# A decoder step on eight cores: x in four transfers, the first weight chunk in four quarters, ScalarE's table loaded on one column, squares behind four tiles

### What is the reference?

```python
def rms_norm(x, g):
    xf = x.astype(jnp.float32)
    y = xf * lax.rsqrt(jnp.mean(xf * xf, axis=-1, keepdims=True) + EPS)
    return (y * g.astype(jnp.float32)).astype(x.dtype)

def sgu_mixer(h, w_in, ln_g, ln_b, w_s, b_s, w_out):
    z = jax.nn.gelu(h @ w_in)
    u, v = jnp.split(z, 2, axis=-1)
    v = layer_norm(v, ln_g, ln_b)
    ...
```

### What was edited?

x comes in four transfers (tiles 0, 1, 2-3, 4-7), and the first weight chunk in four quarters of 512 columns, each with its own semaphore, issued in turn with x; the second half of x is now issued behind chunk 1, not ahead of it. Each quarter is rounded and subtracted by itself, and TensorE waits for quarters. ScalarE does a one-column Identity before it waits for data. The squares of tiles 0 to 3 follow all four tiles and quarters, those of tiles 4 to 7 follow the split of chunk 1; GpSimd makes its copies of four tiles ahead of the four sums. `row_stats` and its place are as before.

```diff
+X_PARTS = ((0, 1), (1, 2), (2, 4), (4, 8))
...
-            sp.dma_start(x[:, 0:4, :], x_in[:, 0:4, :]).then_inc(x_ld, 16)
+            def x_load(i):
+                k = slice(*X_PARTS[i])
+                sp.dma_start(x[:, k, :], x_in[:, k, :]).then_inc(x_parts[i], 16)
+
+            def first_load(i):
+                c = slice(512 * i, 512 * i + 512)
+                sp.dma_start(raw[:, 0, c], stream[0, :, c]).then_inc(first_in[i] if i < 3 else w_in[0], 16)
+
             sp.dma_start(gains[:, :, :], gains_in).then_inc(gain_ld, 16)
-            load(0)
-            sp.dma_start(x[:, 4:8, :], x_in[:, 4:8, :]).then_inc(x_ld2, 16)
-            for q in range(1, RAW):
-                load(q)
+            x_load(0)
+            first_load(0)
+            x_load(1)
+            first_load(1)
+            x_load(2)
+            first_load(2)
+            first_load(3)
+            load(1)
+            x_load(3)
+            load(2)
             sp.dma_start(wsr[:, :, :], ws_in).then_inc(ws_ld, 16)
             sp.dma_start(wmask[:, :], wmask_in).then_inc(ws_ld, 16)
             load(RAW)
...
             def v_chunk(q):
 
                 b, half = q // 2, q % 2
-                weights_ready(q)
+                if q:
+                    weights_ready(q)
                 order = [(kk, t) for kk in range(4) for t in (0, 1)] + [(kk, 2) for kk in range(4)] if half == 0 else \
                     [(kk, t) for t in V_ENDS for kk in range(4)]
                 for kk, t in order:
                     k, bank = 4 * half + kk, (3 * b + t) % 6
+                    if q == 0 and t == 0:
+                        if kk < 3:
+                            pe.wait_ge(first_lo, kk + 1)
+                        else:
+                            weights_ready(0)
                     if b == 0 and t == 0:
                         pe.wait_ge(h_lo, k + 1)
                     if b == 0 and t == 2:
...
 
         @block.scalar
         def _(act):
+            def first_split_hi(i):
+                c = slice(512 * i, 512 * i + 512)
+                act.wait_ge(first_in[i] if i < 3 else w_in[0], 16)
+                act.activation(wh[:, 0, c], raw[:, 0, c], ACT.Copy).then_inc(first_hi if i < 3 else w_hi, 1)
+
             act.wait_ge(consts, 1)
+            act.activation(table_set[:, :], eps[:, :], ACT.Identity)
             act.wait_ge(gain_ld, 16)
-            for m in range(KD):
-                if m in (0, 4):
-                    act.wait_ge((x_ld, x_ld2)[m // 4], 16)
+            for m in range(4):
+                if m < 3:
+                    act.wait_ge(x_parts[m], 16)
                 norm_hi(act, 0, m)
+                first_split_hi(m)
+            for m in range(4):
                 norm_square(act, 0, m)
-                if m in (1, 4, 7):
-                    split_hi(act, m // 3)
+            act.wait_ge(x_parts[3], 16)
+            for m in range(4, KD):
+                norm_hi(act, 0, m)
+                if m == 5:
+                    split_hi(act, 1)
+            for m in range(4, KD):
+                norm_square(act, 0, m)
+            split_hi(act, 2)
 
             def tok_root():
 
...
 
         @block.vector
         def _(dve):
-            for m in range(KD):
+            def first_split_lo(i):
+                c = slice(512 * i, 512 * i + 512)
+                if i < 3:
+                    dve.wait_ge(first_hi, i + 1)
+                else:
+                    dve.wait_ge(w_hi, 1)
+                dve.tensor_tensor(wl[:, 0, c], raw[:, 0, c], wh[:, 0, c].bitcast(f32),
+                                  sub).then_inc(first_lo if i < 3 else w_lo, 1)
+
+            for m in range(4):
                 norm_lo(dve, 0, m)
-                if m in (1, 4, 7):
-                    split_lo(dve, m // 3)
+                first_split_lo(m)
+            for m in range(4, KD):
+                norm_lo(dve, 0, m)
+                if m == 5:
+                    split_lo(dve, 1)
+            split_lo(dve, 2)
             norm_recip(dve, 0)
             dve.wait_ge(root_tok, 1)
             dve.reciprocal(rtok[:, :], rtok[:, :]).then_inc(rstd_tok, 1)
...
             pool.memset(ones[:, :], 1.0).then_inc(consts, 1)
             pool.memset(v[:, 2, :], 0.0).then_inc(consts, 1)
             for m in range(KD):
-                norm_sum(pool, 0, m)
                 pool.wait_ge(h_lo, m + 1)
                 pool.tensor_copy(x_end(m).rearrange("p (a n) -> p a n", a=2), xs[:, m, :, N - TW[2]:N]).then_inc(ends_in, 1)
+                if m == 3:
+                    for i in range(4):
+                        norm_sum(pool, 0, i)
+            for m in range(4, KD):
+                norm_sum(pool, 0, m)
             pool.wait_ge(ws_ld, 32)
             pool.tensor_tensor(wsr[:, :, :], wsr[:, :, :],
                                wmask[:, :].unsqueeze(1).to_broadcast([128, GROUPS, WIN + NL]), mult).then_inc(ws_masked, 1)
```

More of the change, by code:

```diff
@@ L192, in step_program @@
         eps = sb("eps", [128, 1])
+        table_set = sb("table_set", [128, 1])
         gains = sb("gains", [128, 4, KD])
@@ L278, in step_program @@
         w_in = [sem(f"w_in{i}") for i in range(RAW + EXTRA)]
-        x_ld, gain_ld, ws_ld, bs_ld, table_ld, conv_ld, attn_ld = (
-            sem(n) for n in ("x_ld", "gain_ld", "ws_ld", "bs_ld", "table_ld", "conv_ld", "attn_ld"))
+        gain_ld, ws_ld, bs_ld, table_ld, conv_ld, attn_ld = (
+            sem(n) for n in ("gain_ld", "ws_ld", "bs_ld", "table_ld", "conv_ld", "attn_ld"))
         ln_ld = [sem("ln_ld0"), sem("ln_ld1")]
-        x_ld2 = sem("x_ld2")
+        x_parts = [sem(f"x_part{i}") for i in range(len(X_PARTS))]
+        first_in = [sem(f"first_in{i}") for i in range(3)]
+        first_hi, first_lo = sem("first_hi"), sem("first_lo")
         w_hi, w_lo = sem("w_hi"), sem("w_lo")
```

### Where does the old version spend its time?

How to read it: one execution, slowest core, us unless ns; L and a number is a source line. 1 busy time by engine, 2 the same in 40 slices (tenths; PEclk the granted TensorE clock), 3 DMA queues, 4 the chain that set the end, 5 groups by cost and what they waited for, 6 DMA issues and landing times.

```text
span 644.2 us, 10687 instructions; the slowest of 8 cores (629.5 to 644.2 us)
## 1 busy us (share of the span) xinstructions
PE 619.7 (96%) x4362; PEld 593.5 (92%) x4362; DVE 422.8 (66%) x653; ACT 287.8 (45%) x425; POOL 146.3 (23%) x194
## 2 busy tenths in 40 slices
PE   1999999998999999999999999999999899999998
PEld 1888899998999999999999999999758899999998
DVE  3645499998566488888888564534661489999200
ACT  5545462443354356555555444320421676664100
POOL 4600057661123011111110022221210243333000
PEclk9989997998989988888888888899767799999889
DMA  8984527553344245354444435366302588777770
GB/s 257 247 301 163 192 83 172 156 148 138 128 180 149 86 176 190 139 195 140 188 145 183 177 152 195 133 196 174 122 1 86 194 268 278 275 267 268 237 255 14
DMA packets 20593, 113.50 MB, mean 176 GB/s; under 512 B 2712, under 2 KB 6680, under 8 KB 7608
## 3 DMA queue, kind: packets, MB, share of 16 engines
q1 hardware_dynamic: 20544, 112.82, 52.6%
HBM read 111.43 MB, written 1.63 MB: 176 GB/s over the span
## 4 chain that ended last, share of the span: by engine, by line
PE 82%; DVE 9%; issue 3%; ACT 3%; DMA 2%; POOL 0%; SPq 0%; DVEq 0%; ACTq 0%; POOLq 0%
PE ps L641 17%; PE ps L635 14%; PE ps L636 14%; PE ps L632 14%; PE ps L587 10%; PE ps L638 7%; DVE vl L1052 3%; DVE wl L349 2%; PE ps L752 2%; DVE v L1047 2%; ACT wh L341 1%; DMA raw<-stream 1%; DMA extra<-stream 1%; DVE u L1060 1%; PE ps L789 1%
## 5 line engine op out<-in xcount | busy, mean ns | idle before, releaser
L349 DVE TENSOR_TENSOR wl<-raw,wh 128x2048 fp32r<-128x2048 f32 (+1 forms) x71 | 161.1, 2270 | 99.9 <-ACT wh L341 99.9
L641 PE MATMUL ps<-xs,wl 128*128 128x270 f32 (+1 forms) x776 | 216.3, 279 | 0.0
L341 ACT ACTIVATE wh<-raw 128x2048 fp32r<-128x2048 f32 (+1 forms) x71 | 130.2, 1834 | 73.4 <-PE ps L641 46.7
L641 PEld LDWEIGHTS ps<-xs,wl 128*128 128x128 f32 x776 | 159.5, 206 | 0.0
L635 PE MATMUL ps<-xs,wh 128*128 128x270 f32 x512 | 156.9, 306 | 0.0
L636 PE MATMUL ps<-xs,wh 128*128 128x270 f32 x512 | 155.8, 304 | 0.0
L636 PEld LDWEIGHTS ps<-xs,wh 128*128 128x128 f32 x512 | 108.2, 211 | 0.2
L635 PEld LDWEIGHTS ps<-xs,wh 128*128 128x128 f32 x512 | 107.8, 211 | 0.2
L938 ACT ACTIVATE cb<-a_ring,conv 128x270 f32<-128x270 f32 (+1 forms) x66 | 35.8, 574 | 86.8 <-DVE a_ring L1136 86.8
L638 PE MATMUL ps<-xs,wh 128*128 128x284 f32 x264 | 69.4, 350 | 1.8 <-DVE xs L380 1.8
L1150 DVE SCALAR_TENSOR_TENSOR cb<-a_ring,conv,cb 128x270 f32<-128x270 f32 (+1 forms) x176 | 65.1, 432 | 0.0
(11 more groups left out here) (178 smaller groups left out, 1107.2 us busy)
## 6 DMA issues: line engine op xcount, KB each, us to landing
raw<-stream SPq DMA_DIRECT2D x84, 1024.0 KB, 6.0
extra<-stream SPq DMA_DIRECT2D x16, 1024.0 KB, 5.4
lngb<-ln_in SPq DMA_DIRECT2D x8, 256.0 KB, 7.0
x<-x_in SPq DMA_DIRECT2D x2, 540.0 KB, 7.5
bs<-bs_in SPq DMA_DIRECT2D x1, 1080.0 KB, 12.9
wsr<-ws_in SPq DMA_DIRECT2D x1, 568.0 KB, 15.4
y_out<-x SPq DMA_DIRECT2D x8, 71.0 KB, 4.2
table<-table_in SPq DMA_DIRECT2D x1, 516.0 KB, 19.7
```

The source lines that it names most:

```text
L341: act.activation(wh[:, i % SPLIT, c], chunk_buffer(q)[:, c], ACT.Copy).then_inc(w_hi, 1)
L349: dve.tensor_tensor(wl[:, i % SPLIT, c], chunk_buffer(q)[:, c], wh[:, i % SPLIT, c].bitcast(f32), sub).then_inc(w_lo, 1)
L641: ins = pe.matmul(o, low, hi[:, k, c], start=False, stop=k == K - 1, skip_group_check=True)
```

### What were the times without the change?

| what | value |
|---|---|
| time, median of 3 | 641.02 us (640.87 to 643.27) |
| profiled execution: its own time | 645.96 us |
| its span on the slowest core (core 6) | 644.2 us |
| TensorE busy | 619.7 us, 96% of the span |
| VectorE, ScalarE, GpSimd busy | 66%, 45%, 23% |
| TensorE idle before its first product (core 6) | 13.8 us |
| all its later waits for another engine, by the trace | about 7.4 us in all, none over 1.9 us |
| ScalarE's first table load | 6.05 to 7.33 us |
| one `norm_hi`, one square, one `norm_lo` | 0.51, 0.41, 0.52 us |
| one copy to `gh`, least | 0.28 us |
| first issue of chunk 0; of the second half of x | 1.65 us; 2.12 us |

### What did the forecast say?

TensorE was taken to set the time, through when it starts and whether it must stop. Later row sums 1.6 plus second slow start 1.8 made 3.4 us more, less 0.8 for rest: 643.6 us forecast, range 640.2 to 646.6.

### Faster or slower?

Slower: a run takes 1.0% more time than it did.

The changed kernel took 649.00 us (median of 8 runs, 646.06 to 681.41) beside 642.26 us for the kernel before (8 runs, 639.69 to 645.21): ratio 1.0105, 95% interval 1.0068 to 1.0143. It is slower by about 6.7 us. Runs in which the cores of a die were held at a lower clock than the others are left out of the ratios; in the last experiment nearly every run had such cores, so it has no ratio, and its spans are those of the cores granted 0.957 or more. The profiled execution of the changed kernel took 647.97 us, its slowest core, core 4, 646.2 us.

What follows compares the result with a forecast made beforehand.

Steps and rivals of the forecast that it cites:

- where the gain goes: On TensorE: first product at about 7.5 us instead of 13.8, the early start becoming some 8 us idle before the row sums.
- the 8 us of the forecast: TensorE's predicted idle stretch between the end of chunk 0, at about 16.5 us, and the row sums, at about 24.7.
- The chain behind the landing: From landing of x's second half to row sums: rounding, subtraction, a copy and four sums, together 9.6 us.
- it lands about 3 us later, at 15: Second half of x, behind 1.05 MB of chunk 1 at 329 GB/s, lands at 15 us instead of 12.1.
- 1.8 us for a second slow start, less 0.8 for rest: On TensorE after the idle stretch: low clock again costs about 1.8 us; 0.8 taken off for more clock afterwards.
- credit for rest: 0.8 us taken off because a rested TensorE may be granted more clock in the stretch behind the idle.
- 3.4 us were forecast before the credit: Total added time: 1.6 us for row sums starting later plus 1.8 us for a second slow start.

Runs made afterwards that it cites:

- the last experiment: The changed kernel and the kernel before, both unaltered, run on one later chip; core spans 631.7 us beside 625.8, no ratio.
- the first pair of traces: Profiled executions of the kernel before and the changed kernel on the first chip, granted about 0.92 clock; core spans 637.4 and 641.9 us.

### Why was the prediction wrong?

**The cause.** The changed kernel is slower because TensorE, having done the first chunk early, stands idle for some 7 to 8 us (ahead of the row sums, median of the cores: 7.8 us on one chip, 6.9 on another) until the last of eight sums of squares is ready. It goes on 3.3 us later than before (26.75 instead of 23.45 us after the start, both kernels on one chip), and then works at 1.2 GHz for 4 to 7 us more, which costs about 3 us more by the end of the v stage (56.3 instead of 53.2 us from the row sums on). With the row sums moved behind the second chunk, so that TensorE need not wait there, the cores took 628.1 us (median) beside 626.2 before the change on the same chip, 1.9 us more. Three kernels that still waited there (x's second half sent ahead of the second chunk again; x and the first chunk sent whole; both) took 5.8 to 6.0 us more on that chip. By the slowest core the move gave less, 634.7 us where these three took 636.6 to 637.7: the later row sums brought a new wait for ScalarE on four cores, and two of these, the longest of the trace (632.1 and 633.5 us), were granted the low clock again.

**The step that held: where the gain goes.** The prediction said that the first product would come at about 7.5 us instead of 13.8, and that this would turn into idle time ahead of the row sums. The first product came at 8.3 us and the idle time was 7.8 us. That its length fits the 8 us of the forecast is luck in part: the first chunk ended at 19.3 us (median of the cores) and not at 16.5, with waits of up to 1.7 us for its later quarters, and the row sums came as much later than forecast.

**The chain behind the landing held as well.** It was put at 9.6 us from the landing of x's second half to the row sums. On core 4 it took 28.67 - 19.12 = 9.55 us.

**The step that failed first: "it lands about 3 us later, at 15".** ScalarE took up the first tile of that half at 17.9 us (19.1 on core 4). The sum took a landing at 12.1 us, put 1.05 MB at 329 GB/s (read at 12 to 16 us before) in front of it, and took the transfers as indifferent to their size. The 3 us for the place held: with x and the first chunk sent whole, the half landed at 13.0 us ahead of the second chunk and at 16.4 behind it. Two parts were missing. It landed at 13.0 and not 12.1 us there, though as many bytes were ahead of it as before the change; why was not traced. And with x and the first chunk cut, it landed at 17.2 to 17.9 and not at 16.4; its issue then began at 5.8 to 8.7 us and not at 2.6. Cut into tiles and quarters, the transfers moved 168 GB/s between 2 and 10 us where they had moved 262.5, with the transfer engines nearly as busy (0.89 of the time instead of 0.96; on core 4, from 6 to 8 us, a busy share of 1.02 for 177 GB/s, against 1.00 for 319 GB/s with whole transfers). The Trainium skill's page "DMA: Bandwidth & Descriptors", section Bandwidth, says to batch transfers to 1 MiB or more, and gives a far lower rate for small ones; the direction agrees with these rates, while its figures are for another way of issuing and were not tested here.

**The same step was also built on the wrong start.** Even at 15 us the half would not have been taken up. ScalarE was held by the four squares behind the last quarter: with x and the first chunk sent whole and x's second half ahead of the second chunk, as before the change, the half was there at about 13.0 us and was taken up at 17.14; the row sums then came at 26.69. Nothing of this wait was in the sum. The late data and the new order each hold the row sums back to about 26.1 to 26.7 us by themselves. Measured from the changed kernel's 26.75 to 27.48, undoing the cut and the place of x gave 0.1 to 0.8 us there, undoing the order of squares, sums and splits 0.6 to 1.4, and both together 2.9 to 3.7: row sums at 23.82, the kernel at 1.0026 (1.0013 to 1.0038) of the kernel before. Even that kernel gained nothing from its first product at 12.2 instead of 14.0 us: it idled 1.8 us ahead of the row sums.

**The term that was mis-sized: 1.8 us for a second slow start, less 0.8 for rest.** Together 1.0 us was forecast, and about 3 us was measured on one chip. The granted clock had fallen to 0.50 within the idle stretch, and it stayed there for 4 to 7 us after work began again, not 3.6: on one core from 26.25 to about 33.5 us. The row sums themselves took 1.32 us instead of about 0.8. There was no credit for rest to be seen there, since the kernel before ran at 1.00 through the whole stretch. On the chip of the first pair of traces the loss was 1.8 us. There the two cores that had kept 1.00 before the change lost 2.5 and 2.8 us; the other six, granted 0.90 to 0.95 in this stretch before, lost 1.9 (median). These six had been granted 0.81 from 21.7 to 23.9 us on, for 7 to 15 us; after the change they were granted 1.00 between the end of the second slow start and 39 us. So a credit of about the size forecast can be read from this one pair of traces, and the slow start is the part that was sized too low. With idle products in the gap the stretch fell from 56.3 or 57.3 to 54.9 us. The Trainium skill's page "TensorE: Matmul & The Clock Gate", Part 1, says that the low clock is the default state and that activity releases it. The trace agrees: on that core 0.50 in the idle stretch and 1.00 at 34 to 36 us, after TensorE had been busy again since 26.25.

**The sum.** 3.4 us were forecast before the credit, 6.7 were measured: 3.3 to 3.9 instead of 1.6 for the later row sums, 1.8 to 3.1 instead of 1.0 for the clock. The two make up about the 5.5 us by which the next stage began later on one chip, and the 6.0 us on the other, where the cores' spans grew by 5.9: there nothing was lost behind it. The 6.7 us are those of the slowest core of many runs, and what sets them apart from these medians was not traced. The direction was right and the size by a factor of 2.6 too small (2.6 against 6.7 us), outside the range.

### What carries over to other kernels?

An early start is worth only what the next fixed wait leaves of it: find the first instruction that needs everything (here the row sums) and walk back from it, not only from data arrival but from when each engine in the chain is free. Two causes that end at nearly the same time hide each other: undone one by one they looked small (at best 0.8 and 1.4 us of 3.7), so undo them together too. Transfers cut small to be early can make all the others late, and a new idle stretch on TensorE has to be priced twice, as time and as clock.

### What did the runs show of the hardware?

- The low clock can come after the gap. With idle products put into the idle stretch, one core was left with a gap of 2.23 us, closed at 26.6 us; its products were still 0.23 us apart at 28.1 and 0.42 apart from 28.35 to 31.8. Five of the eight cores did this, with gaps of 1.26 to 2.86 us and the small row sums between gap and products; in the kernel with the old order of squares and sums and whole transfers seven of eight cores had gaps of 0.96 to 2.17 us and stayed at 1.00. So a gap of that size is a risk, not a certain cost.
- A copy of 128x128 on GpSimd, 0.28 us at best, took 2.35 us when it ran beside VectorE's 2.34 us subtraction over 128x2048, and ended just behind it (18.43 + 2.35 against 18.29 + 2.34). Sums on GpSimd placed beside such a subtraction are stretched in the same way (2.04 us instead of 0.7).
- The issue of a transfer took 0.38 to 0.43 us for each of the first six in the changed kernel, and up to 2.87 us from the seventh on. It is not only the small ones: with x and the first chunk whole, the fifth took 0.43 to 2.37 us. A transfer late in such a list can be late before it starts.
- On one chip the kernel before stood at 629 to 631 us or at 635 to 638 us from run to run, according to whether a few cores were granted 0.93 or 0.97; a difference as large as most of those studied here.
